# A weight pair that arrives as two 1 MB transfers, one for the even and one for the odd partitions

### What does this kernel compute?

```python
def hybrid_layer(h, w_in, b_in, ...):
    xn = rmsnorm(h, g_pre_mix)
    z = xn @ w_in + b_in
    mq, mk, mv, mi, mf, mo, aq, ak, av, ga, gb = split_sections(z)
    hm = mlstm_chunkwise(...)
...
    ya = hm.reshape(B, L, M_HEADS * M_V).astype(dt) * jax.nn.sigmoid(mo)
    yb = swa_sink_attention(...)
    y = (jax.nn.sigmoid(ga) * (ya @ w_a) + jax.nn.sigmoid(gb) * (yb @ w_b)) @ w_out
    h = h + rmsnorm(y, g_post_mix)
    h = h + rmsnorm(conv_ffn(rmsnorm(h, g_pre_ffn), w_up, conv_w, conv_b, w_down), g_post_ffn)
    return h
```

### What was edited?

The host lays the 119 pairs out in another order: for each pair first the 64 even partitions (16 KB each, 1 MB contiguous in memory), then the 64 odd ones. The kernel issues two transfers for a pair, each into every second partition of the same two slots of `raw`. Both count on the semaphore of the pair, and TensorE waits for both. The size of the contiguous piece that goes into one partition stays 16 KB; the singles, the last pieces and all computation are as they were.

```diff
     singles = np.concatenate([stream[:2], stream[SINGLE_FROM:-2]])
     pairs = stream[2:SINGLE_FROM].reshape(SINGLE_FROM // 2 - 1, 2, P, UNIT)
-    return singles, np.ascontiguousarray(pairs.transpose(0, 2, 1, 3)), last
+    pairs = pairs.reshape(-1, 2, P // 2, 2, UNIT).transpose(0, 3, 2, 1, 4)
+    return singles, np.ascontiguousarray(pairs), last
...
-    w_pairs, w_singles = given("w_pairs", SINGLE_FROM // 2 - 1, P, 2, UNIT), given("w_singles", N - SINGLE_FROM, P, UNIT)
+    w_pairs, w_singles = given("w_pairs", SINGLE_FROM // 2 - 1, 2, P // 2, 2, UNIT), given("w_singles", N - SINGLE_FROM, P, UNIT)
...
             turn, slot = divmod(u // 2, PAIRS)
-            return pair_full[slot], 16 * (turn if slot == 0 else turn + 1)
+            return pair_full[slot], 32 * (turn if slot == 0 else turn + 1)
...
                 slot = 2 * (pair % PAIRS)
-                sp.dma_start(raw[:, slot:slot + 2, :], w_pairs[pair - 1]).then_inc(pair_full[pair % PAIRS], 16)
+                for parity in range(2):
+                    sp.dma_start(raw[parity:P:2, slot:slot + 2, :], w_pairs[pair - 1, parity]).then_inc(pair_full[pair % PAIRS], 16)
```

### What did one profiled run look like?

The page is one execution under the profiler, slowest core; times in us unless marked ns, Lnnn a source line. Parts: engine busy times, 40 slices in busy tenths (PEclk is TensorE's granted clock), DMA queues, the critical chain, the costliest instruction groups (busy, mean ns, idle before and its releaser), DMA issues.

```text
span 892.8 us, 11575 instructions; the slowest of 8 cores (888.9 to 892.8 us)
## 1 busy us (share of the span) xinstructions
PE 731.5 (82%) x4241; PEld 312.3 (35%) x4241; DVE 179.0 (20%) x494; ACT 92.8 (10%) x234; POOL 7.1 (1%) x28
## 2 busy tenths in 40 slices
PE   3999999999999978676785997777688788566896
PEld 2356565553333334322222342222222222000564
DVE  0340243233111110021102322221222222000001
ACT  3020022111110000020001110000000000000000
POOL 2000000000000000000000000000000000000000
PEclk9999999999999999989998999998988988755999
DMA  9999999999999999999999999999999999999996
GB/s 276 338 338 341 341 338 338 325 340 338 340 342 340 335 346 338 337 344 340 342 344 341 344 320 346 344 339 342 346 340 339 335 346 338 341 344 326 314 333 202
DMA packets 24682, 297.72 MB, mean 333 GB/s; under 512 B 2855, under 2 KB 3436, under 8 KB 3828
## 3 DMA queue, kind: packets, MB, share of 16 engines
q1 hardware_dynamic: 23904, 295.84, 97.5%
q10 hardware_dynamic: 724, 1.14, 0.5%
HBM read 296.70 MB, written 0.26 MB: 333 GB/s over the span
## 4 chain that ended last, share of the span: by engine, by line
DMA 60%; PE 36%; DVE 2%; issue 1%; ACT 1%; DVEq 0%; SPq 0%; ACTq 0%
DMA raw<-w_pairs 45%; PE ps_acc L1015 20%; DMA raw<-w_singles 13%; PE ps_fold L1077 3%; PE ps_x L1205 2%; PE ps_x L1178 2%; PE ps_x L1029 2%; PE ps_x L1026 1%; DMA x_tok<-x_token 1%; PE ps_acc L1009 1%; PE ps_x L1093 1%; PE ps_x L1051 1%; PE ps_x L1219 0%; PE ps_fold L1093 0%; PE ps_acc L1093 0%
## 5 line engine op out<-in xcount | busy, mean ns | idle before, releaser
L1015 PE MATMUL ps_acc<-raw,op_x 128*34 128x512 f32 x704 | 182.9, 660 | 54.1 <-DMA raw<-w_pairs 49.4
L1015 PE MATMUL ps_acc<-raw,xn 128*34 128x512 f32 x576 | 136.7, 606 | 9.5 <-DMA raw<-w_pairs 8.3
L765 DVE COPY folded_in<-ps_acc 34x512 f32<-34x512 f32 (+2 forms) x59 | 39.9, 676 | 367.6 <-PE ps_acc L1015 267.4
L1015 PEld LDWEIGHTS ps_acc<-raw,op_x 128*34 128x34 f32 x704 | 43.1, 119 | 163.5 <-issue 162.4
L1012 PE MATMUL ps_acc<-raw,g_op 128*32 128x512 f32 x264 | 50.3, 841 | 30.5 <-DMA raw<-w_singles 26.2
L563 ACT COPY folded_in<-ps_acc 34x512 f32<-34x512 f32 (+2 forms) x59 | 33.3, 565 | 392.5 <-PE ps_acc L1015 291.5
L1015 PE MATMUL ps_acc<-raw,op_b 128*34 128x512 f32 x256 | 60.9, 608 | 13.3 <-DMA raw<-w_pairs 13.3
L1077 PEld LDWEIGHTS ps_fold<-fold_two,folded_in 128*128 128x128 f32 x416 | 54.3, 204 | 49.1 <-issue 48.9
L1077 PE MATMUL ps_fold<-fold_two,folded_in 128*128 128x34 f32 x416 | 60.1, 292 | 1.3 <-DVE folded_in L765 1.3
L1015 PEld LDWEIGHTS ps_acc<-raw,xn 128*34 128x34 f32 x576 | 31.2, 113 | 80.2 <-issue 79.2
L1015 PE MATMUL ps_acc<-raw,op_a 128*34 128x512 f32 x128 | 32.4, 649 | 14.1 <-DMA raw<-w_pairs 7.6
(11 more groups left out here) (235 smaller groups left out, 457.2 us busy)
## 6 DMA issues: line engine op xcount, KB each, us to landing
raw<-w_pairs SPq DMA_DIRECT2D x119, 2048.0 KB, 31.0
raw<-w_singles SPq DMA_DIRECT2D x40, 1024.0 KB, 13.0
x_tok<-x_token SPq DMA_DIRECT2D x2, 1024.0 KB, 9.0
raw<-w_last SPq DMA_DIRECT2D x1, 1152.0 KB, 10.8
raw<-w_last SPq DMA_DIRECT2D x2, 384.0 KB, 8.8
x_last<-x_token ACTq DMA_DIRECT2D x1, 512.0 KB, 9.9
params<-params ACTq DMA_DIRECT2D x1, 265.0 KB, 13.6
w_gate_in<-w_gate ACTq DMA_DIRECT2D x1, 128.0 KB, 16.9
```

The source lines that it names most:

```text
L765: nc.vector.tensor_copy(folded_in[64:64 + r, n % 2, 0:width], ps_acc[n % 2][64:64 + r, 0:width]).then_inc(evac_down, 1)
L1015: last = nc.tensor.matmul(acc[64 * half:64 * half + NQ, :], operand[name][:, k, :], w_k, start=(k < 2), stop=(k >= KT - 2))
```

### How long did it take before?

| | before |
|---|---|
| time, median of 3 runs | 886.57 us (886.07 to 918.22) |
| the profiled execution's own time | 894.6 us |
| its span on the slowest core (core 2) | 892.8 us |
| spans of the eight cores | 888.9 to 892.8 us |
| TensorE matmuls busy | 731.5 us, 82% |
| VectorE busy, ScalarE busy | 179.0 us, 92.8 us |
| bytes moved by DMA | 297.72 MB, 333 GB/s over the span |
| DMA packets | 24682, of which 2855 under 512 B |

### Did it help?

Change in run time: -0.21%.

The changed kernel takes 883.93 us (median of 9 runs; lowest 882.86) against 886.57 us. The ratio is 0.9979 with a 95% interval of 0.9969 to 0.9988: about 1.9 us faster (the two medians alone differ by 2.6 us), clear of noise, and far under 2%.

The account below looks back on a forecast made before the run. The prediction took the stream of weights through the DMA engines as the bound. It summed 886.6 us plus 0 to 7 us for added completion writes, with the issues off the path: 888 us, 878 to 900 us in 8 of 10 cases.

Parts of the forecast that it names:

- the term for the second transfer: DMA engines, pairs' stream: one completion write more per engine and added transfer, put at 0, at most 7 us.
- no price: Singles at 770 to 800 us, 1 MB transfers with packets half as long, move 344 GB/s; so added completions cost 0.
- What bounds the kernel: Stream of weights on the DMA engines: 249.6 MB at 341 GB/s, 732 us; only a change of rate moves it.
- The issues: SyncE's queue: 119 added issues of 328 ns, 39 us in all, off the path, since it waits 586.3 us for TensorE.
- The rival: Pairs' transfers into every second partition run at 323 GB/s: pairs 773 us, kernel 928 us; slower by over 2%: chance 0.10.
- The forecast's 872 us: Pairs' stream at 347 GB/s, 2% more than any long stretch shows, gives 872 us; faster by over 2%: chance 0.08.

### Why was the prediction wrong?

**The main cause of the outcome.** The stream of pairs got 0.25% faster because each pair comes as two shorter transfers. Both kernels were run and profiled again on a second chip: there the last pair landed at 758.8 us with the change and at 760.7 us in the kernel before, and from there to the end both need 130 us. It is not the memory layout: among cores with a granted clock of 0.895 or more, the median span was 889.2 us with the change, 889.4 us with even and odd partitions read out of the old layout, and 891.1 us with the kernel before. Nor does it need the parity: with both transfers writing all 128 partitions in 8 KB pieces, two transfers took 897.5 us and one took 899.0 us (on a third chip), though there the single transfer was timed on few such cores and the order of the pieces differs too. What inside the DMA engines makes split transfers faster is not settled.

**The step that failed** was the term for the second transfer. I took it to be all price and no return, the added completion writes at 0 to 7 us, and so came to 888 us, slower by 1.4 us, where the kernel became 1.9 us faster. The measured 883.93 us lies inside the 878 to 900 us that I gave; the direction was wrong. The price exists: a completion write takes an engine 9 ns, 119 more of them 1.1 us. What I left out is that with the split the packets get shorter as well, by 1.9 ns of 768.3 ns, 1.8 us over the 952 packets of an engine. By this account the packets win with two transfers per pair and the writes with four (892.0 us, 1.1 us over the kernel before on that chip); it gets the signs right and the sizes only to within 1.2 us. Nothing in the profile of before showed this gain. With no row for either sign, the sum should have run to both sides of the time before, and the honest central value was that time itself.

**The evidence for "no price" was unsound.** I argued from the single units, with 1 MB transfers and 8 KB pieces at 344 GB/s, that neither more completions nor shorter pieces cost anything. That was 30 us of one core, and in the second profile of the kernel before the same stretch moved 339 GB/s. With all pairs moved in 8 KB pieces the rate fell to 336 GB/s and the median span of cores at a granted clock of 0.895 or more was 899.0 in place of 890.9 us: short pieces cost 8 us here. The change kept its pieces at 16 KB, so the error did no harm to the sum, but a price read from so short a stretch was no bound.

**What bounds the kernel was right.** The DMA engines' share is 1.00 before and after, and only the rate moved the end. **The issues were off the path, as said, though mis-sized:** 238 of 577 ns, 98 us more than before where I had put 39 us; SyncE's largest total of waits for TensorE fell by 94 us, from 586.3 to 492.6 us, and the DMA engines' share stayed at 1.00.

**The rival looked for the loss in the wrong split.** I feared 323 GB/s and 928 us from writing every second partition. No such loss exists for parity: 340 GB/s and more. It exists, and far larger, for the split that looks more natural: with the partitions 0 to 63 and 64 to 127 the slowest core was held at 216 GB/s and the kernel took 1251.08 us, where the kernel before took 905.9 us on that chip. (The forecast's 872 us for a rate 2% higher, 347 GB/s, was rounded: 249.6 MB at 347 GB/s are 719 us and give 874 us.) The Trainium skill, DMA: Bandwidth & Descriptors, section "Rules for kernel authors", advises against two transfers to disjoint halves of the partitions, since they serialize; the runs agree for contiguous halves (1.28 times the time or more) and differ for even and odd ones, which gain 0.2%.

### What carries over to other kernels?

When a transfer must be split by partitions, split it so that each part still spreads over the whole buffer (every second partition, not the lower and the upper half): here the one gained 0.2% and the other lost 28% or more. A transfer has a price and may have a return, and both lie near 1 us in 890 here; with no row that shows either, forecast no change and give both directions their chance. Before two traces are compared, hold each profiled execution against its kernel's timed median: 8 of the 11 us between these two had nothing to do with the change.

### What did the runs show of the hardware?

- With each pair split into a transfer for the partitions 0 to 63 and one for 64 to 127, all eight cores moved only 216 to 248 GB/s from 100 to 300 us, and the slowest stayed at 216 to 218 GB/s up to 740 us with a DMA share of 1.01; the kernel before moves 338 to 342 GB/s. Four cores came out of it and moved 346 to 359 GB/s from 500 to 740 us, with the completions of several pairs overlapping.
- In that kernel the cores 0 and 1, 2 and 3, 4 and 5, 6 and 7 each had one long and one short span in the profiled execution (968.2 and 1207.5 us, for one). From 500 to 740 us core 0 moved 357 GB/s, more than any core of the kernel before moved in a long stretch, while core 1 moved 223:

```profile
core 1: us, PE busy (x) PEld busy (x) DVE busy (x) ACT busy (x) POOL busy (x), PEclk, DMA share, GB/s
...
500.00:740.00 240.00, 151.06 (x630) 57.14 (x626) 26.68 (x68) 14.68 (x28) 0.89 (x3) 0.78 1.01 223
```

  So the 340 GB/s of the kernel before is not what the 16 engines of a core can move at most; it looks like a share of something that two cores have in common. By the Trainium skill, HBM Reference, section "Specifications (TRN2)", the two cores of a domain share its bandwidth; the trace fits that, without proving it.
- Two issues in a row, each into every second partition, took 577 ns each at the median; the single ones of the kernel before took 328 ns. Two in a row into all 128 partitions, in 8 KB pieces, took 433 ns each, single ones 368 ns.
- Pieces of 8 KB in place of 16 KB cost about 1% of the rate (336 against 339 to 341 GB/s).
